# Second layer's memory attention run as steps 24 to 31 of the differential attention's pipeline, and five low parts moved from GpSimd to VectorE

**Profile.** The page is one execution under the profiler, slowest core; times in us unless marked ns, Lnnn a source line. Parts: engine busy times, 40 slices in busy tenths (PEclk is TensorE's granted clock), DMA queues, the critical chain, the costliest instruction groups (busy, mean ns, idle before and its releaser), DMA issues.

```text
span 999.9 us, 10377 instructions
## 1 busy us (share of the span) xinstructions
PE 833.0 (83%) x3928; PEld 605.3 (61%) x3928; DVE 452.6 (45%) x651; ACT 471.7 (47%) x694; POOL 417.9 (42%) x257
## 2 busy tenths in 40 slices
PE   4899996699779999994399999875899389999970
PEld 3666654478567667662277897553578267676740
DVE  1657788634525545331700002755624545554416
ACT  4436656732135666553412224875623146565621
POOL 2510022233035766655414332785341146767531
PEclk8999997799989999997599999976899689999995
DMA  7222225112548999957125322000011759999826
GB/s 284 85 85 91 76 84 186 49 64 85 211 157 301 340 373 356 362 204 301 57 74 213 109 100 77 9 1 1 22 43 56 267 194 341 354 371 361 312 89 241
DMA packets 35667, 174.58 MB, mean 175 GB/s; under 512 B 8320, under 2 KB 10016, under 8 KB 19360
## 3 DMA queue, kind: packets, MB, share of 16 engines
q1 hardware_dynamic: 23600, 152.10, 41.2%
q0 software_dynamic: 9984, 19.13, 5.4%
q10 hardware_dynamic: 2032, 2.67, 0.8%
HBM read 164.82 MB, written 24.25 MB: 189 GB/s over the span
## 4 chain that ended last, share of the span: by engine, by line
PE 61%; DVE 13%; ACT 9%; DMA 6%; POOL 5%; issue 5%; SPq 1%; DVEq 0%; POOLq 0%; ACTq 0%; PEldq 0%
PE ps L1512 28%; PE ps L1806 18%; PE ps L1707 7%; DMA ring<-in_units 4%; PE ps L1768 3%; POOL ring_low L493 2%; ACT ring_high L721 2%; DVE arena L1139 2%; DMA arena<-expert_rows 1%; DVE h L1390 1%; PE ps L1525 1%; ACT L797 1%; DVE arena L1166 1%; PE ps L1662 1%; POOL hnT_low L505 1%
## 5 line engine op out<-in xcount | busy, mean ns | idle before, releaser
L493 POOL TENSOR_TENSOR ring_low<-ring,ring_high 128x2048 fp32r<-128x2048 f32 (+1 forms) x22 | 97.3, 4428 | 120.9 <-ACT ring_high L721 96.5
L1512 PE MATMUL ps<-expw,memT 128*128 128x512 f32 x256 | 115.3, 593 | 0.6 <-ACT memT L947 0.6
L1512 PE MATMUL ps<-expw_low,ring_high 128*96 128x512 f32 (+1 forms) x256 | 105.6, 412 | 7.7 <-issue 3.7
L1512 PE MATMUL ps<-hnT_low,ring_high 128*96 128x512 f32 (+1 forms) x256 | 100.7, 393 | 0.0
L1512 PE MATMUL ps<-expw_low,ring_low 128*96 128x512 f32 (+1 forms) x256 | 100.7, 393 | 0.0
L721 ACT ACTIVATE ring_high<-ring 128x2048 fp32r<-128x2048 f32 (+1 forms) x27 | 48.1, 1785 | 80.7 <-DMA ring<-in_units 80.3
L1806 PE MATMUL ps<-ring_high,arena_low 128*128 128x512 f32 x240 | 81.9, 410 | 2.9 <-DVE arena_low L1316 2.9
L537 POOL TENSOR_TENSOR expw_low<-expw,arena_low 128x2048 fp32r<-128x2048 f32 x12 | 61.8, 5153 | 38.8 <-ACT arena_low L701 38.8
L1512 PEld LDWEIGHTS ps<-expw,memT 128*128 128x128 f32 x256 | 46.3, 190 | 47.4 <-issue 47.2
L1806 PE MATMUL ps<-expw_low,arena_low 128*128 128x512 f32 x176 | 71.4, 406 | 0.0
L1806 PE MATMUL ps<-arena_low 128*128 128x512 f32 x192 | 65.2, 412 | 4.7 <-DVE arena_low L1316 4.7
(11 more groups left out here) (258 smaller groups left out, 1899.4 us busy)
## 6 DMA issues: line engine op xcount, KB each, us to landing
expw<-in_experts SPq DMA_DIRECT2D x76, 1024.0 KB, 9.9
ring<-in_units SPq DMA_DIRECT2D x31, 1024.0 KB, 5.0
ring<-in_experts SPq DMA_DIRECT2D x20, 1024.0 KB, 8.0
arena<-expert_rows SPq DMA_DIRECT2D x16, 512.0 KB, 7.0
xs_rows<-arena SPq DMA_DIRECT2D x8, 512.0 KB, 11.9
h<-in_x SPq DMA_DIRECT2D x4, 512.0 KB, 10.2
out<-xs_all SPq DMA_DIRECT2D x4, 512.0 KB, 2.6
bias_rows<-hnT ACTq DMA_DIRECT2D x6, 192.0 KB, 6.1
```

The lines of the kernel that those rows point to most:

```text
L493: pool.tensor_tensor(part(ring_lo, n), part(ring, n), part(ring_hi, n).bitcast(F32), ALU.subtract).then_inc(unit_lo, 1)
L1512: ins = mm(dst, lhsT, rhs, start=(k == 0), stop=(k == len(pairs) - 1))
```

**Timings so far.**

| what | value |
|---|---|
| median of 3 runs | 1000.45 us (997.8 to 1001.48) |
| profiled execution, its time / its span | 1001.62 us / 999.9 us |
| PE busy | 833.0 us (83%) |
| DVE, ACT, POOL busy | 452.6, 471.7, 417.9 us |
| the three L1139 operations of one chunk, POOL idle (start 111.64) | 2.31 us |
| recurrence's last DVE operation (L1167) | starts 174.75, takes 0.69 us |
| low parts by POOL (L493), 128x2048 | 4.5 to 4.6 us each |
| low parts by DVE (L1180), 128x1536 | 1.76 us each |
| DVE L1390 alone (start 480.09) | 1.28 us |

**Reference program.**

```python
def diff_attention(q, k, v, ...):            # per block of 128 queries
    s = einsum('nbhqd,nbhkd->nbhqk', qb, kb) * scale + bias   # n = 2 maps
    p = softmax(s)                            # causal
    o = einsum('bhqk,bhkd->bhqd', p[0] - lam * p[1], vh)
    return rmsnorm(o, subln_g) * (1.0 - lambda_init)

def memory_attention(q_mem, mem_k, mem_v):
    s = einsum('bshd,bmhd->bhsm', qh, mem_k) * (MEM_HEAD_DIM ** -0.5)
    return einsum('bhsm,bmhd->bshd', softmax(s), mem_v)

for i in range(DEPTH):
    ...
    tok = rglru_mixer(...) if i % 2 == 0 else diff_attention(...)
    mo = memory_attention(q_mem, kv[:, :, 0], kv[:, :, 1])
    h = h + concatenate([tok, mo]) @ w_out[i]
    h = h + hier_moe(rmsnorm(h, norm_ffn_g[i]), ...)
return rmsnorm(h, final_norm_g)
```

**Change tried.** The memory attention of layer 1 becomes steps 24 to 31 (N = 32) of the differential attention's loops on all four engines: two heads per step, ACT's exponential reads PSUM directly, POOL multiplies by the reciprocal sums, the transposed tile goes through bank 4 and the values through bank 5. The block normalization of the last query block falls into these steps too. The low parts of units 10 and 11 (QMA, OUTA) and of the second layer's first three units (INB to INB+2) move from POOL to DVE; in the recurrence DVE now makes a low part one turn later, behind `decay`. ACT's `high(OUTA + 2)` moves behind layer 0's memory attention.

```diff
@@ -65,7 +65,12 @@
 def low_by_dve(n):
-    return INA + RING <= n < QMA
+    return INA + RING <= n <= OUTA or INB <= n < INB + RING
+def dve_lows(n):
+    return sum(low_by_dve(k) for k in range(INA, n + 1))
@@ -342,6 +347,8 @@
         MS = len(MSTEPS)
+        ND = len(STEPS)
+        N = ND + MS
         CAT_PAIRS = (HEADS + 2) // 2
@@ -389,7 +396,7 @@
             def load_gain(L):
-                sp.wait_ge(m_oev, MS + MS * L)
+                sp.wait_ge(*((m_oev, MS), (d_oev, N))[L])
                 sp.dma_start(gain, ffn_g[L:L + 1, :].to_broadcast([P, D])).then_inc(gain_in, 16)
@@ -571,10 +578,6 @@
             for c in range(RB):
-                if c == RB - 3:
-                    low(QMA)
-                if c == RB - 2:
-                    low(OUTA)
                 put_chunk(c)
@@ -584,8 +587,6 @@
             expert_rows(0)
-            for n in range(INB, INB + RING):
-                low(n)
             overflow_rows(0)
@@ -603,24 +604,27 @@
             def weights(i):
-                b, hd = STEPS[i]
-                nk, e = (b + 1) * P, E[i % 4]
+                e = E[i % 4]
                 pool.wait_ge(d_rec, i + 1)
+                if i >= ND:
+                    e = e[:, :, 0:MEM]
+                    pool.tensor_tensor(e, e, rec[:, i % 4, :].unsqueeze(2).to_broadcast([P, 2, MEM]), ALU.mult).then_inc(d_p, 1)
+                    return
+                nk = (STEPS[i][0] + 1) * P
                 pool.tensor_tensor(ratio[:, 0:1], rec[:, i % 4, 1:2], rsum[:, i % 4, 0:1], ALU.mult).then_inc(d_ratio, 1)
...
-            for i in range(len(STEPS)):
+            for i in range(N):
                 weights(i)
...
                     low(OUTB + 1)
-            subnorm(NT - 1)
             low_cat(1)
-            pool.wait_ge(m_oev, 2 * MS)
+            pool.wait_ge(d_oev, N)
             low(OUTB + 2)
@@ -848,15 +852,10 @@
                         turned(i - 1)
-                    if i == 2 and L == 1:
-                        block_out(NT - 1)
-                        act.wait_ge(d_otev, 2 * NT)
                     if i >= 2:
...
                         high_cat(L, i - 2)
-                    if i == 2 + done and L == 0:
-                        high(OUTA + 2)
                 act.wait_ge(m_oev, MS + MS * L)
@@ -873,35 +872,46 @@
                 def softmax(i):
-                    b, hd = STEPS[i]
-                    s, nk = i % 2, (b + 1) * P
+                    s = i % 2
                     act.wait_ge(d_nmx, i + 1)
+                    if i >= ND:
+                        act.wait_ge(d_pt, i - 3)
+                        for n in range(2):
+                            last = act.activation(E[i % 4][:, n, 0:MEM], bank(2 * s + n)[:, 0:MEM], ACT.Exp,
+                                                  bias=nmx[:, s, n:n + 1], accum_out=rsum[:, i % 4, n:n + 1])
+                        last.then_inc(d_exp, 1)
+                        return
+                    nk = (STEPS[i][0] + 1) * P
                     for n in range(2):
...
                 def turned(i):
-                    b, hd = STEPS[i]
+                    tiles = STEPS[i][0] + 1 if i < ND else 2 * MT
                     s = i % 2
...
                         act.wait_ge(d_o, i - 1)
-                    act.activation(PTs[s][:, 0:b + 1, :], bank(4).rearrange("p (c q) -> p c q", c=4)[:, 0:b + 1, :],
+                    act.activation(PTs[s][:, 0:tiles, :], bank(4).rearrange("p (c q) -> p c q", c=4)[:, 0:tiles, :],
                                    ACT.Copy).then_inc(d_ptev, 1)
...
                 def result(i):
+                    act.wait_ge(d_o, i + 1)
+                    if i >= ND:
+                        t, hp = MSTEPS[i - ND]
+                        act.activation(cat[:, HEADS + hp, t * P:(t + 1) * P], bank(5)[:, 0:P], ACT.Copy).then_inc(d_oev, 1)
+                        return
                     hd = STEPS[i][1]
-                    act.wait_ge(d_o, i + 1)
                     if hd == 0 and i // HEADS >= 2:
...
-                n = len(STEPS)
+                n = N
                 act.wait_ge(small_in, 32)
...
                 for i in range(n + 3):
-                    if i + 1 < n and i != 1:
+                    if i + 1 < ND and i != 1:
                         far_scores(i + 1)
@@ -918,6 +928,12 @@
                             block_out((i - 3) // HEADS - 1)
+                    if i >= n:
+                        if i == n:
+                            act.wait_ge(d_otev, 2 * NT)
+                        high_cat(1, i - n)
+                act.wait_ge(d_oev, N)
+                high_cat(1, CAT_PAIRS - 1)
@@ -1008,6 +1024,7 @@
             memory_attention(0)
+            high(OUTA + 2)
             high(OUTA + 3)
@@ -1032,7 +1049,6 @@
             diff_attention(lambda: store_unit(QMB - INB))
-            memory_attention(1)
             high(OUTB + 3)
@@ -1095,6 +1111,12 @@
                                   ALU.subtract).then_inc(up_low[0], 1)
+            def low(n):
+                dve.wait_ge(unit_hi, split_before(n) + 1)
+                dve.tensor_tensor(part(ring_lo, n), part(ring, n), part(ring_hi, n).bitcast(F32), ALU.subtract
+                                  ).then_inc(unit_lo_dve, 1)
@@ -1174,11 +1196,8 @@
                         decay(c - 1)
-                    if INA + RING + c < QMA:
-                        n = INA + RING + c
-                        dve.wait_ge(unit_hi, split_before(n) + 1)
-                        dve.tensor_tensor(part(ring_lo, n), part(ring, n), part(ring_hi, n).bitcast(F32), ALU.subtract
-                                          ).then_inc(unit_lo_dve, 1)
+                    if 1 <= c and INA + RING + c - 1 <= OUTA:
+                        low(INA + RING + c - 1)
@@ -1200,14 +1219,10 @@
                         dve.wait_ge(m_exp, i + MS * L)
-                        if i == 1 and L == 1:
-                            dve.wait_ge(d_oev, len(STEPS))
                         link(dve.reciprocal(rec[:, s, :], rsum[:, s, :]))
...
                                           rec[:, s, :].unsqueeze(2).to_broadcast([P, 2, MEM]), ALU.mult).then_inc(m_p, 1)
-                    if i == 1 and L == 1:
-                        squares_of(NT - 1)
@@ -1406,12 +1421,17 @@
                 def scores(i):
+                    s = i % 2
+                    S = ps[:, 2 * s:2 * s + 2, :]
+                    dve.wait_ge(d_s, i + 1)
+                    if i >= ND:
+                        dve.wait_ge(d_exp, i - 1)
+                        dve.tensor_reduce(nmx[:, s, :], S[:, :, 0:MEM], AXX, ALU.max, negate=True).then_inc(d_nmx, 1)
+                        return
                     b, hd = STEPS[i]
-                    s, nk = i % 2, (b + 1) * P
+                    nk = (b + 1) * P
                     near = min(nk, NEAR)
                     far = nk - near
-                    S = ps[:, 2 * s:2 * s + 2, :]
-                    dve.wait_ge(d_s, i + 1)
                     if i >= 4:
@@ -1453,10 +1472,11 @@
             experts_dve(0)
+            for n in range(INB, INB + RING):
+                low(n)
             overflow(0)
...
             diff_attention()
-            memory_attention(1)
             low_cats(1)
@@ -1491,7 +1511,7 @@
                 if low_by_dve(n):
-                    pe.wait_ge(unit_lo_dve, n - INA - RING + 1)
+                    pe.wait_ge(unit_lo_dve, dve_lows(n))
                 else:
@@ -1676,22 +1696,13 @@
                 pe.wait_ge(job_ev, jobs[0])
-                if L == 0:
-                    pe.wait_ge(a_cat, RB)
-                else:
-                    pe.wait_ge(d_nmx, len(STEPS))
+                pe.wait_ge(a_cat, RB)
                 scores(0)
...
                         scores(i + 1)
-                    if i == 1 and L == 1:
-                        pe.wait_ge(d_ptev, len(STEPS))
-                        pe.wait_ge(d_oev, len(STEPS))
                     if 1 <= i <= n:
                         turn(i - 1)
-                    if i == 2 and L == 1:
-                        turn_out(NT - 1)
-                        pe.wait_ge(d_otev, 2 * NT)
                     if i >= 2:
@@ -1707,7 +1718,11 @@
-                pe.wait_ge(m_oev, MS + MS * L)
+                if L == 0:
+                    pe.wait_ge(m_oev, MS)
+                else:
+                    pe.wait_ge(d_oev, N)
+                    pe.wait_ge(d_otev, 2 * NT)
                 for j in range(chunks - 4):
@@ -1896,34 +1911,51 @@
                 def scores(i):
+                    s = i % 2
+                    if i >= ND + 2:
+                        pe.wait_ge(d_exp, i - 1)
+                    elif i >= 2:
+                        pe.wait_ge(d_nmx, i - 1)
+                    if i >= ND:
+                        t, hp = MSTEPS[i - ND]
+                        for n in range(2):
+                            r = slice(n * DH, (n + 1) * DH)
+                            ins = mm(bank(2 * s + n)[:, 0:MEM], qmT[r, hp, t * P:(t + 1) * P], kTm[r, hp, :],
```

(25 more changed lines are left out.)

**Effect.** The edit saved 2.3% of the run time.

| what | before | after |
|---|---|---|
| median | 1000.97 us (4 runs, 997.8 to 1001.79) | 977.12 us (4 runs, 975.01 to 978.14) |
| ratio, 95% interval | | 0.9765 [0.9738, 0.9792] |
| profiled execution, its time / its span | 1001.62 / 999.9 us | 978.14 / 976.3 us |
| DVE, POOL busy | 452.6, 417.9 us | 439.5, 405.4 us |
| mean granted PE clock | 0.913 | 0.921 |

A forecast was written before the change was run, and what follows sets the result against it. The prediction took PE's 13.29 us a chunk as the recurrence's floor and priced the other stretches on the chain separately: 1000.5 - 11 - 1.5 - 6 - 5, about 977 us, 8 times in 10 between 969 and 986.

The forecast's parts named there:

- The recurrence falls to TensorE's pace: Recurrence loop: low parts behind `decay` let it run at PE's 13.29 us a chunk instead of 14.4, ending 11 us earlier.
- ScalarE's rounding out of the first memory attention: First layer's memory attention: ACT's rounding inside it was on the chain, so moving it gives 1.5 us.
- GpSimd's three low parts off VectorE's first residual operation: After the first layer's experts: idle DVE makes these low parts, so its residual operation is no longer slowed: 6 us.
- The second memory attention in the pipeline: Layer 1: first scores about 8 us earlier as pipeline steps; single banks, last block's subnorm and late roundings leave 5 us.
- A busier TensorE keeps its clock: Whole kernel: PE kept busier should not lower its clock, at full grant through the busiest stretch; no loss priced.
- The way to end slower: POOL's multiplications slow DVE, memory steps cost 5 us not 3.4, half the recurrence's gain lost: 1001 to 1006 us; slower 0.03.

**Why the prediction was right in its time, and where its steps were off.**

The main cause of the gain is the recurrence: it ends 11.97 us earlier, of the 23.6 us by which the span is shorter, because VectorE makes each low part of the weights one turn later, when ScalarE has rounded the unit, and no longer waits for that rounding ahead of the scan, and because GpSimd's two low parts no longer stop VectorE's convolutions. With the low parts alone put back to the earlier turn, the recurrence ended at 175.92 us instead of 163.47 (175.44 before the change), and the kernel took 989.33 us instead of 977.12.

**The recurrence falls to TensorE's pace, 11 us: right, 12.0 measured.** The prediction read that TensorE needs 13.29 us a chunk where the other engines took 14.4: after the change the chain of waits holds TensorE alone, at 13.29 us a chunk, to the end of the seventh chunk's projections (134.91), and then a weight load, ScalarE and VectorE. It took the eighth chunk's projections to run from 135.9 to near 149 and the end to come about 15 us behind: they ran from 135.19 to 148.18, and the end is at 163.47 ("near 164"). It said that the low part fits behind `decay`, where VectorE waits for the square root: it starts without a wait and the scan follows at once, but it stood behind `decay` before as well, and what helps is the later turn. It gave both late convolutions 6.47 us; one took 6.87, so GpSimd's low parts cost 4.6 and 4.2 us, and both convolutions are back to 2.32 us.

The prediction added two causes to one price; the runs part them. From the kernel before, the later turn with GpSimd still making the low parts of units 10 and 11 brings the end from 175.44 to 168.17 (7.27 us; that kernel takes 981.27 us), and taking these two from GpSimd as well brings it to 163.47 (4.70 us more). Taking them from GpSimd without the later turn brings nothing (175.92). One wait stood in no line of the prediction: before, VectorE stood still for 7.20 us at its second low part, whose unit had only just landed, and the changed kernel begins its first scan 8.24 us earlier (71.88 against 80.12).

**ScalarE's rounding out of the first memory attention, 1.5 us: right for the rounding, though the stretch gave 2.4.** From the recurrence's end to the output projection it is 27.37 us before and 24.93 after. In three other kernels with the rounding behind the memory attention it is 24.92 to 24.93. In the kernel that differs there by the rounding alone (low parts moved, rounding still inside) it is 26.38, so the rounding costs 1.45 us; the prediction had read its price from its time on the chain (1.65 us). The other 1.0 us came with the low parts: with their old places and the rounding inside it is 27.39 us. What shortens the stretch there, no run shows.

**GpSimd's three low parts off VectorE's first residual operation, 6 us: high, 4.93 measured.** The operation went from 7.24 to 1.28 us, which is the 6 us. But the rows of the next token tile land only then, and VectorE waits 0.92 us for them: the second in line takes a part of what the first gives back. With GpSimd making the three again this stretch is 4.95 us longer and the kernel takes 981.42 us; but its output projection of layer 1 starts only 3.05 us later and its span is 3.1 us longer (979.4), so part of this gain is lost again behind it (see the clock, below).

**The second memory attention in the pipeline, 5 us: low, 6.35 measured** from differential step 22 to the output projection. The prediction held that its scores come 8 us earlier and that single banks and the roundings at the end give part back. VectorE's first maximum of a memory step is at 669.93, 2.2 us behind its first operation (L1439) in differential step 22; before, it was 11.6 us behind (695.42 against 683.83), so 9.4 us earlier. The single banks make a step 2.20 us, less than the 3.4 us that the separate pipeline took on average (27 us in eight steps), so they cost little. The roundings at the end cost nothing visible: the first low part of the concatenated rows ends at 698.7 (POOL, 696.36 and 2.36 us), and ScalarE's last result at 698.66. With the pipeline alone this stretch is 6.15 us shorter (31.32 instead of 37.47) and the kernel takes 995.11 us, ratio 0.9952.

**A busier TensorE keeps its clock: true for the mean (0.913 to 0.921), not for each stretch.** This is the step that missed. In the first 4 us of layer 1's projections the granted clock was 0.50, the lower of its two levels (1.2 GHz), after the change and 0.63 before, and the first 48 matmuls took 13.38 instead of 12.54 us. This loss goes with the three low parts that left GpSimd: the 48 matmuls took 12.54 to 12.59 us in the three kernels in which GpSimd makes them and 13.32 to 13.70 in the four in which VectorE does, and in the 4 us ahead of them the granted clock was 0.93 in the three and 0.50 in the four.

From the first differential scores to step 22 it took 77.06 instead of 75.71 us, with the granted clock at 0.68 in the last 28 us of it (0.85 before), though at 0.98 in the 36 us ahead of those (0.90 in 34.6 us before). The other traces have 75.69 and 75.71 us where GpSimd makes the three low parts, and 75.96, 77.39 and 77.40 where VectorE does. From the first layer's output projection to its last expert it took 259.81 instead of 258.76 us; the other five traces lie between 257.37 and 261.32, so this loss has no shown cause.

The three losses (0.85, 1.35, 1.05 us) sum to 3.25 us; with 1.16 us gained behind the second output projection they are why pieces worth 25.7 us (12.0, 2.4, 4.9, 6.4) gave 23.6. That the clock made the first two is read from the windows, not tried. The prediction's pieces sum to 23.5 us: three of its stretches gave more (by 1.0, 0.9 and 1.35 us) and one gave less (by 1.1), and the losses that it put at nothing took up the difference, so it is partly luck that the sum is this close.

The windows view shows the first loss, with busy times of PE, PEld, DVE, ACT and POOL, then PE's granted clock, the DMA share and GB/s; first the changed kernel, then the kernel before:

```profile
479.50:483.50 4.00, 0.29 (x3) 0.05 (x1) 3.57 (x3) 1.20 (x2) 1.62 (x1) 0.50 0.31 69
483.50:487.50 4.00, 4.00 (x10) 3.13 (x11) 0.00 (x0) 0.00 (x0) 1.51 (x1) 0.50 0.36 128
487.50:491.50 4.00, 4.00 (x18) 3.27 (x17) 0.00 (x0) 0.05 (x1) 0.00 (x0) 0.92 0.00 0
```

```profile
497.80:501.80 4.00, 0.29 (x3) 0.06 (x1) 3.57 (x3) 1.21 (x2) 1.63 (x1) 0.93 0.27 62
501.80:505.80 4.00, 4.00 (x12) 3.22 (x13) 0.00 (x0) 0.00 (x0) 1.51 (x1) 0.63 0.39 136
505.80:509.80 4.00, 4.00 (x19) 3.33 (x18) 0.00 (x0) 0.60 (x1) 0.00 (x0) 1.00 0.00 0
```

TensorE was as little busy in the 19 us ahead of both (7.84 and 7.88 us, mean granted clock 0.59 in both). Why the clock still stood at the lower level in one of them when the projections began, no run here tells.

**The way to end slower**, GpSimd's multiplications slowing VectorE until a memory step costs 5 us, did not come: a step costs 2.20 us and GpSimd's multiplication 1.04.

The two blocks that the change took away are what the Trainium skill describes: "SBUF — State Buffer", section "SBUF: two separate sides", says that a GpSimd operation that reads SBUF and a VectorE operation with two SBUF inputs contend for a shared port pair as an exclusive lock and not as a split of bandwidth: the one that starts first holds it for its whole instruction and the other is blocked. The trace agrees (the low part reads SBUF, and the convolution has two inputs there): convolutions of 2.31 us took 6.47 us beside a GpSimd operation of 4.5 us, which itself took no longer. And by "GPSIMD Engine Reference", section "Key points", VectorE is about twice as fast elementwise: here a 128x2048 low part takes 2.29 us on VectorE and 4.5 to 4.6 us on GpSimd.

**What to carry to other kernels.**

An elementwise operation whose result is needed only a turn later should be made in the turn in which its own input is ready, in front of a wait that comes anyway. Undoing only this in the changed kernel cost 12 us; moving the work to the faster engine without it gained nothing in the recurrence. Before two costs in one loop are added up, ask which engine is the floor under the loop (13.29 us a turn here), since it caps what they can give together. A GpSimd operation here held VectorE's elementwise operations on SBUF for what was left of its own duration (about 4 us of 4.5), so it is priced by what VectorE does at that moment, not by GpSimd's share of busy time.

**What the runs showed of the hardware that was not expected.**

VectorE did not get in between GpSimd operations that follow one another. The three low parts of the kernel before run from 464.35 to 477.76; the timeline of POOL up to the second one's end:

```profile
464.35 8.96 POOL L493 TENSOR_TENSOR ring_low<-ring,ring_high 128x2048 fp32r<-128x2048 f32 x2
```

VectorE's operation starts at 471.61, within the second (it ends at 473.31), and ends at 478.85, 1.1 us after the third: about its own length alone, so it stood through the change from second to third. With the three put back on GpSimd the same was seen: started 458.33, ended 465.62, GpSimd's end 464.52.

A small operation can be held as long as a large one. In the changed kernel a VectorE operation on 128x6 elements, which takes 0.17 us elsewhere, takes 4.33 us beside a GpSimd low part (timeline of DVE, then of POOL):

```profile
663.50 4.33 DVE L1209 TENSOR_SCALAR small<-small 128x6 f32<-128x6 f32 x1
```

```profile
663.29 4.50 POOL L500 TENSOR_TENSOR ring_low<-ring,ring_high 128x2048 fp32r<-128x2048 f32 x1
```

It is on the chain of waits both before and after (4.20 us of "issue" at 679.62 and 663.53), so it is left to be had; no run tried it.

Not every operation is held. In the kernel before, two maxima read from PSUM (0.69 us each where POOL is idle, 1.29 for both here) and a reciprocal of 128x2 elements ran at their usual length beside a GpSimd low part, and the multiplication behind them, 0.69 us elsewhere, took 3.03 (timeline of DVE, then of POOL):

```profile
176.32 1.29 DVE L1198 TENSOR_REDUCE small<-ps 128x2 f32<-128x512 f32 x2 [0.89 <-PE ps L1650]
178.10 0.17 DVE L1205 RECIPROCAL small<-small 128x2 f32<-128x2 f32 x1 [0.49 <-ACT expw L824]
178.30 3.03 DVE L1207 TENSOR_TENSOR expw<-expw,small 128x512 f32<-128x512 f32 x1
```

```profile
176.26 4.51 POOL L493 TENSOR_TENSOR ring_low<-ring,ring_high 128x2048 fp32r<-128x2048 f32 x1
```
